# Summing the short conv's three taps on ScalarE and VectorE in place of diagonal matmuls, in a one-layer decoder step on 8 cores

### What is the reference?

```python
D_MODEL, SEQ, CONV_WIDTH = 1024, 2048, 3
def _causal_conv(u, buf, w):
    t = u.shape[1]
    full = jnp.concatenate([buf.astype(u.dtype), u], axis=1)
    y = full[:, 0:t] * w[0]
    for tap in range(1, CONV_WIDTH):
        y = y + full[:, tap:tap + t] * w[tap]
    return y, full[:, t:]
...
    proj = h @ w_in
    b_gate, c_gate, xa, q, k, v, ga, gb = jnp.split(proj, cuts, axis=-1)
    u = c_gate * xa
    uc, new_conv = _causal_conv(u, conv_buf, conv_w)   # depthwise, one weight a channel and tap
    ya = (b_gate * uc) @ w_conv_out
...
    mixed = jax.nn.sigmoid(ga) * ya + jax.nn.sigmoid(gb) * yb
```

### Which lines change?

The diagonals and their matmuls go. ScalarE writes the newest tap's product, from `uext`, in f32 to an accumulator; VectorE adds the two others to it in two passes and then multiplies by B, read from PSUM. B alternates between banks 6 and 7 by group and is held until that product. The accumulators are the buffers of the former B copy and of `ge`. In the list, `cu` now counts as no TensorE work, so the attention's units are spaced by the projections alone.

```diff
-            base.append((("cu",) + steps[s - 1], 3 * sizes[steps[s - 1][1]]))
+            base.append((("cu",) + steps[s - 1], 0))
...
+        acc = [B_all.bitcast(F32), ge_all.bitcast(F32)]
...
 # TensorE
-                        take(6)
-                        proj8(6, n, lambda kc: wv[:, kc, 0, :], lambda kc: hT[:, kc, g0:g0 + n]).then_inc(
+                        take(6 + gi)
+                        proj8(6 + gi, n, lambda kc: wv[:, kc, 0, :], lambda kc: hT[:, kc, g0:g0 + n]).then_inc(
                             S["pe_cB"], tick("pe_cB", ci, j, gi))
-                        held[6] = [("act_cB", (ci, j, gi))]
-                    elif kind_ == "cu":
-                        take(7)
-                        e.wait_ge(S["dve_u"], at("dve_u", ci, j, gi))
-                        e.wait_ge(S["dve_dg"], at("dve_dg", ci, j))
-                        for tap in range(3):
...
-                            ins = e.matmul(ps[:, 7, 0:n], lhsT=dgc[j % 2][:, tap, :], rhs=rhs, start=(tap == 0), stop=(tap == 2))
-                        held[7] = [("dve_cv", (ci, j, gi))]
+                        held[6 + gi] = [("dve_cv", (ci, j, gi))]
...
 # ScalarE
-                    elif kind_ == "cb":
-                        e.wait_ge(S["pe_cB"], at("pe_cB", ci, j, gi))
+                    elif kind_ == "cu":
                         if j > 0:
                             e.wait_ge(S["dve_cv"], at("dve_cv", ci, j - 1, gi))
-                        e.activation(out=B_sb[gi][:, 0:n], in_=ps[:, 6, 0:n], func=AF.Copy)
+                        e.wait_ge(S["dve_u"], at("dve_u", ci, j, gi))
+                        e.activation(out=out, in_=in_, func=AF.Identity, scale=w2)   # acc <- uext * w2
...
                     elif kind_ == "g1":
+                        elif gi == 0:
+                            e.wait_ge(S["dve_cv"], at("dve_cv", ci, 7, 1))
...
 # VectorE
-                            e.tensor_tensor(out=dgc[us][:], in0=ident_b[:].unsqueeze(1).to_broadcast([128, 3, 128]),
-                                            in1=taps.unsqueeze(2).to_broadcast([128, 3, 128]), op=ALU.mult)
...
-                        e.wait_ge(S["pe_cU"], at("pe_cU", ci, j, gi))
-                        e.wait_ge(S["act_cB"], at("act_cB", ci, j, gi))
-                        e.tensor_tensor(out=AR[:, 16 + j, g0:g0 + n], in0=ps[:, 7, 0:n], in1=B_sb[gi][:, 0:n], op=ALU.mult)
+                        e.wait_ge(S["act_acc"], at("act_acc", ci, j, gi))
+                        e.scalar_tensor_tensor(out=accv, in0=taps[1], scalar=wcol[1], in1=accv, op0=ALU.mult, op1=ALU.add)
+                        e.wait_ge(S["dve_u1"], at("dve_u1", ci, j, gi))
+                        e.scalar_tensor_tensor(out=accv, in0=taps[0], scalar=wcol[0], in1=accv, op0=ALU.mult, op1=ALU.add)
+                        e.wait_ge(S["dve_u2"], at("dve_u2", ci, j, gi))
+                        e.wait_ge(S["pe_cB"], at("pe_cB", ci, j, gi))
+                        e.tensor_tensor(out=AR[:, 16 + j, g0:g0 + n], in0=ps[:, 6 + gi, 0:n], in1=acc[gi][:, 0:n], op=ALU.mult)
```

More of the change, by code:

```diff
@@ L136, in order_mid @@
             base.append((("adaG", (j - 5) // 2), 0))
-    base.append((("cu",) + steps[-1], 3 * sizes[1]))
+    base.append((("cu",) + steps[-1], 0))
     for j, gi in steps:
@@ L282 @@
          "d_pn", "d_okc", "d_ovc", "d_vc", "d_kc", "d_ok", "d_ov", "d_oc", "d_of",
-         "pe_ada", "pe_T", "pe_qk", "pe_kwin", "pe_v", "pe_S", "pe_PV", "pe_PT", "act_PT", "pe_low", "pe_cC", "pe_cX", "pe_cB", "pe_cU",
+         "pe_ada", "pe_T", "pe_qk", "pe_kwin", "pe_v", "pe_S", "pe_PV", "pe_PT", "act_PT", "pe_low", "pe_cC", "pe_cX", "pe_cB",
          "pe_g1", "pe_gb", "pe_yb", "pe_mx", "pe_fa", "pe_fv", "pe_dn", "pe_sPV",
-         "act_set", "act_ss", "act_ln", "act_rs", "act_xn", "act_mod", "act_qk", "act_kwin", "act_vwin", "act_P", "act_o", "act_cC", "act_cB",
+         "act_set", "act_ss", "act_ln", "act_rs", "act_xn", "act_mod", "act_qk", "act_kwin", "act_vwin", "act_P", "act_o", "act_cC", "act_acc",
          "act_th", "act_tb", "act_fe", "act_fa", "act_halo", "act_fst", "act_ge",
-         "dve_set", "dve_mod", "dve_hT", "dve_hs", "dve_qk", "dve_v", "dve_M", "dve_nm", "dve_rc", "pool_ps", "pool_sink", "dve_bd", "dve_dg", "dve_u", "dve_cst",
+         "dve_set", "dve_mod", "dve_hT", "dve_hs", "dve_qk", "dve_v", "dve_M", "dve_nm", "dve_rc", "pool_ps", "pool_sink", "dve_bd", "dve_u1", "dve_u2", "dve_u", "dve_cst",
          "dve_cv", "dve_t1", "dve_t2", "dve_mg", "dve_mt", "dve_mx", "dve_fh", "dve_fc2", "dve_fc3", "dve_fg",
@@ L369, in build @@
         C_sb = [sb("C_sb%d" % i, [128, 512], F32) for i in range(2)]
-        B_sb = [sb("B_sb%d" % i, [128, 512], BF16) for i in range(2)]
+        B_all = sb("B_all", [128, 1024], BF16)
         uext = [sb("uext%d" % i, [128, 2 + TC], BF16) for i in range(NUE)]
@@ L375, in build @@
         ahalo = sb("ahalo", [128, NJF, 2], BF16)
-        ge = [sb("ge%d" % i, [128, 512], BF16) for i in range(2)]
+        ge_all = sb("ge_all", [128, 1024], BF16)
         tmp = sb("tmp", [128, 1024], F32)
@@ L379, in build @@
         smx = sb("smx", [128, 2, 4, 4], F32)
-        dgc = [sb("dgc%d" % i, [128, 3, 128], BF16) for i in range(2)]
         cst = sb("cst", [128, 8, 34], F32)
@@ L392, in build @@
         PnT = sb("PnT", [128, 1, 128], BF16)
+        B_sb = [B_all[:, i * 512:(i + 1) * 512] for i in range(2)]
+        ge = [ge_all[:, i * 512:(i + 1) * 512] for i in range(2)]
+        acc = [B_all.bitcast(F32), ge_all.bitcast(F32)]
         t2s = [C_sb[i].bitcast(BF16)[:, 0:512] for i in range(2)]
@@ L748, in mid_stage @@
                         wv = wview(k, 3072, "p (k t n) -> p k t n", k=8, t=3)
-                        take(6)
-                        proj8(6, n, lambda kc: wv[:, kc, 0, :], lambda kc: hT[:, kc, g0:g0 + n]).then_inc(
+                        take(6 + gi)
+                        proj8(6 + gi, n, lambda kc: wv[:, kc, 0, :], lambda kc: hT[:, kc, g0:g0 + n]).then_inc(
                             S["pe_cB"], tick("pe_cB", ci, j, gi))
                         unload(("wcv", ci, j), "pe_cB")
-                        held[6] = [("act_cB", (ci, j, gi))]
-                    elif kind_ == "cu":
-                        j, gi = item[1:]
-                        g0, n, kind = groups[gi]
-                        take(7)
-                        e.wait_ge(S["dve_u"], at("dve_u", ci, j, gi))
-                        e.wait_ge(S["dve_dg"], at("dve_dg", ci, j))
-                        for tap in range(3):
[L761 to L764, removed]
-                            ins = e.matmul(ps[:, 7, 0:n], lhsT=dgc[j % 2][:, tap, :], rhs=rhs, start=(tap == 0), stop=(tap == 2))
-                        ins.then_inc(S["pe_cU"], tick("pe_cU", ci, j, gi))
-                        held[7] = [("dve_cv", (ci, j, gi))]
+                        held[6 + gi] = [("dve_cv", (ci, j, gi))]
                     elif kind_ == "g1":
@@ L1079, in mid_stage @@
                         e.activation(out=C_sb[gi][:, 0:n], in_=ps[:, 2, 0:n], func=AF.Copy).then_inc(S["act_cC"], tick("act_cC", ci, j, gi))
-                    elif kind_ == "cb":
+                    elif kind_ == "cu":
                         j, gi = item[1:]
                         g0, n, kind = groups[gi]
-                        e.wait_ge(S["pe_cB"], at("pe_cB", ci, j, gi))
+                        w2 = vecA[:, CONVCOL + 16 + j:CONVCOL + 17 + j]
                         if j > 0:
                             e.wait_ge(S["dve_cv"], at("dve_cv", ci, j - 1, gi))
-                        e.activation(out=B_sb[gi][:, 0:n], in_=ps[:, 6, 0:n], func=AF.Copy).then_inc(S["act_cB"], tick("act_cB", ci, j, gi))
+                        e.wait_ge(S["dve_u"], at("dve_u", ci, j, gi))
+                        if kind == "p":
+                            out, in_ = acc[gi][:, 0:n], uext[j % 2][:, 2 + g0:2 + g0 + n]
+                        else:
+                            out, in_ = sview(acc[gi][:, 0:n]), ues[:, j, :, 2:10]
+                        e.activation(out=out, in_=in_, func=AF.Identity, scale=w2).then_inc(S["act_acc"], tick("act_acc", ci, j, gi))
                     elif kind_ == "g1":
@@ L1393, in mid_stage @@
                         if gi == 0:
-                            if j >= 2:
-                                e.wait_ge(S["pe_cU"], at("pe_cU", ci, j - 2, 1))
-                            taps = vecA[:, CONVCOL:CONVCOL + 24].rearrange("p (t j) -> p t j", t=3)[:, :, j]
-                            e.tensor_tensor(out=dgc[us][:], in0=ident_b[:].unsqueeze(1).to_broadcast([128, 3, 128]),
-                                            in1=taps.unsqueeze(2).to_broadcast([128, 3, 128]), op=ALU.mult).then_inc(
-                                S["dve_dg"], tick("dve_dg", ci, j))
                             if ci > 0:
@@ L1424, in mid_stage @@
                         g0, n, kind = groups[gi]
-                        e.wait_ge(S["pe_cU"], at("pe_cU", ci, j, gi))
-                        e.wait_ge(S["act_cB"], at("act_cB", ci, j, gi))
```

(19 more changed lines are left out.)

### Where does the old version spend its time?

The page is one execution under the profiler, slowest core; times in us unless marked ns, Lnnn a source line. Parts: engine busy times, 40 slices in busy tenths (PEclk is TensorE's granted clock), DMA queues, the critical chain, the costliest instruction groups (busy, mean ns, idle before and its releaser), DMA issues.

```text
span 1359.9 us, 26567 instructions; the slowest of 8 cores (1333.7 to 1359.9 us)
## 1 busy us (share of the span) xinstructions
PE 1201.8 (88%) x8198; PEld 673.7 (50%) x8328; DVE 674.8 (50%) x1363; ACT 647.6 (48%) x1639; POOL 351.8 (26%) x600
## 2 busy tenths in 40 slices
PE   1688989996999998799999899999988689979996
PEld 1355545653565444455555456554544445435543
DVE  0244544246666235555442756643654542666644
ACT  4345546605555622466563455561354455256622
POOL 1045545410110100455451011001155353011110
PEclk9999999999999998899999999999999799989999
DMA  9888575466898582786544578479799455569773
GB/s 171 151 170 129 103 114 96 78 114 118 126 157 158 119 146 47 152 193 139 91 79 80 92 130 149 81 141 126 112 199 175 79 98 94 101 101 156 110 131 104
DMA packets 79942, 167.04 MB, mean 123 GB/s; under 512 B 37888, under 2 KB 40960, under 8 KB 79616
## 3 DMA queue, kind: packets, MB, share of 16 engines
q0 software_dynamic: 38944, 126.59, 57.9%
q1 hardware_dynamic: 35584, 16.51, 6.4%
q10 hardware_dynamic: 5280, 22.25, 5.2%
HBM read 274.04 MB, written 13.89 MB: 212 GB/s over the span
## 4 chain that ended last, share of the span: by engine, by line
PE 73%; DMA 11%; DVE 5%; ACT 4%; issue 4%; POOL 1%; DVEq 0%; ACTq 0%; SPq 0%; POOLq 0%
PE ps L501 57%; PE ps L874 10%; DMA ring<-wdn_t 3%; DMA ring<-wq_t 3%; ACT xn L1009 2%; DMA ring<-wadaT_t 2%; DMA ring<-wcv_t 2%; PE ps L655 1%; DVE smx L1354 1%; DVE sn L1350 1%; PE ps L623 1%; PE ps L585 1%; DMA PnT<-Pn 1%; ACT sn L910 1%; DMA ring<-wmix_t 1%
## 5 line engine op out<-in xcount | busy, mean ns | idle before, releaser
L501 PE MATMUL ps<-hT,ring 128*128 128x512 bf16 (+2 forms) x4437 | 731.6, 322 | 65.1 <-ACT hT L946 22.0
L501 PEld LDWEIGHTS ps<-hT,ring 128*128 128x128 bf16 x4512 | 411.2, 99 | 358.6 <-issue 95.9
L1009 ACT ACTIVATE xn<-sn,smx,att_sb 128x193 bf16<-128x193 f32 (+1 forms) x272 | 145.1, 537 | 90.0 <-DVE smx L1357 89.7
L874 PE MATMUL ps<-ring,arena 128*128 128x512 bf16 x731 | 164.7, 385 | 12.9 <-DMA ring<-wdn_t 12.0
L1636 POOL TENSOR_SCALAR tmp<-xn,smx 128x192 bf16<-128x192 bf16 (+1 forms) x184 | 135.6, 748 | 9.9 <-DVE smx L1364 9.6
L501 PE MATMUL ps<-arena,ring 128*128 128x512 bf16 (+2 forms) x761 | 127.2, 318 | 2.2 <-DVE gp L1271 1.8
L874 PEld LDWEIGHTS ps<-ring,arena 128*128 128x128 bf16 x748 | 73.8, 99 | 103.1 <-issue 18.3
L1506 DVE SCALAR_TENSOR_TENSOR C_sb<-uext,vecB_sb,C_sb 128x512 f32<-128x512 bf16 (+1 forms) x110 | 70.8, 644 | 98.5 <-ACT C_sb L1120 98.2
L1658 POOL DMA_DIRECT2D ring<-wup_t x66 | 34.9, 529 | 317.4 <-PE ps L501 216.6
L910 ACT ACTIVATE sn<-x 128x1024 bf16<-128x1024 f32 x40 | 42.0, 1050 | 154.1 <-DVE x L1282 133.6
L1111 ACT ACTIVATE uext<-ps 128x512 bf16<-128x512 f32 (+1 forms) x110 | 56.4, 512 | 123.9 <-PE ps L501 123.5
(11 more groups left out here) (132 smaller groups left out, 1090.8 us busy)
## 6 DMA issues: line engine op xcount, KB each, us to landing
ring<-wup_t POOLq DMA_DIRECT2D x66, 512.0 KB, 7.7
ring<-wcv_t POOLq DMA_DIRECT2D x24, 512.0 KB, 9.2
ring<-wg_t POOLq DMA_DIRECT2D x24, 512.0 KB, 5.7
ring<-wdn_t POOLq DMA_DIRECT2D x24, 512.0 KB, 7.7
ring<-wadaT_t POOLq DMA_DIRECT2D x16, 512.0 KB, 13.6
ring<-wq_t POOLq DMA_DIRECT2D x12, 512.0 KB, 13.2
ring<-wcv_t POOLq DMA_DIRECT2D x24, 256.0 KB, 10.5
ring<-wgb_t POOLq DMA_DIRECT2D x12, 512.0 KB, 5.4
```

Source lines behind the costliest of these rows:

```text
L501: ins = e.matmul(ps[:, b, 0:n], lhsT=lhs(kc), rhs=rhs(kc), start=(kc == 0), stop=(kc == 7))
L874: ins = e.matmul(ps[:, tt, 0:512], lhsT=AR[:, jf, tt * 128:(tt + 1) * 128], rhs=wv[:, jf - a, :], start=(jf == 0), stop=(jf == NJF - 1))
L1009: ins = e.activation(out=ex[slot][:, i, 0:hi], in_=sn[slot][:, i, 0:hi], func=AF.Exp, scale=scale, bias=smx[:, slot, 3, i:i + 1], accum_ou ...
```

### How long did it take before?

| | before |
|---|---|
| time, median of 3 (lowest to highest) | 1357.8 us (1356.5 to 1359.0) |
| profiled execution, its own time | 1361.4 us |
| span of its slowest core (core 4) | 1359.9 us |
| spans of all cores | 1333.7 to 1359.9 us |
| PE busy | 1201.8 us, 88% |
| DVE busy | 674.8 us, 50% |
| ACT busy | 647.6 us, 48% |
| POOL busy | 351.8 us, 26% |
| chain that ended last, shares | PE 73%, DMA 11%, DVE 5%, ACT 4%, issue 4% |

### Faster or slower?

The kernel now needs 6.6% more time.

The changed kernel took 1448.2 us (median of 4, 1442.6 to 1452.1) against 1357.2 us before: ratio 1.0658, 95% interval 1.0615 to 1.0702. It is 91 us slower.

What follows compares the result with a forecast made beforehand. The prediction took TensorE to pace, loosely, the middle stage of each chunk. Of about 23 us of tap matmuls removed, about 12 us go back to waits for B's bank, leaving 11 to 13 us: 1346 us, range 1329 to 1367.

Steps and rivals of the forecast that it cites:

- TensorE sets the pace: Middle stage of each chunk: TensorE loosely paces it, and removing 144 tap matmuls takes about 23 us off its queue.
- B's bank is held through three VectorE operations: Conv steps: B's projection waits 1 to 1.5 us for its bank; at half of 24 wide steps, about 12 us lost.
- ScalarE trades one copy for another: ScalarE in the conv steps: one copy is exchanged for another; no size was given.
- Part of the passes fills time in which VectorE waited for ScalarE: Conv steps: some added VectorE passes fit its idle time before ScalarE's copy of C, such as 636.3 to 637.95.
- VectorE gains 35 us of work: VectorE, about half busy: 48 us of added passes less 13 us for 24 diagonals, so 35 us more.
- TensorE stood idle 27 us ahead of the taps: TensorE before its taps: 10.6 us for VectorE's product, 16.7 put to issue; these waits mostly turn up at other matmuls.
- The strongest way to the other side: Wide steps lose 1.3 us to B's bank, narrow 0.3 to late u: 38 us against 23, about 1372; slower 0.25.

### Why was the prediction wrong?

Forecast was a gain of 12 us, 1346 us in a range of 1329 to 1367; measured were 91 us of loss. **The main cause is the place of one ScalarE pass in the order of its work.** The change replaced three diagonal matmuls a conv step by one ScalarE pass (the newest tap) and two VectorE passes. It made ScalarE write the newest tap into the accumulator at a point of its list that, in 26 of 48 steps, lies behind the four exponentials of an attention unit, which themselves wait for VectorE. VectorE's tap passes wait for that write (70.7 us in all), the product with B waits behind them, and B's PSUM bank waits for the product (TensorE: 84.8 us). With that one pass moved ahead of the exponentials, the kernel took 1377.5 us instead of 1448.2: 71 of the 91 us.

- *TensorE sets the pace, so its 144 tap matmuls, 23 us, are the gain.* This first term failed. With 96 of the 144 left out of the kernel before, nothing else changed, it took 1.0046 times its time (interval 1.0012 to 1.0081) in place of the 12 to 16 us less that the term asks for. TensorE was 82 of 86 us busy in such a stretch, which looks like a bound, but the conv steps took 85.8 us in place of 85.3 when 3.3 us of it went. The tap matmuls mostly lay in time in which TensorE would have waited for the copy of C and for VectorE.
- *B's bank is held through three VectorE operations: 1 to 1.5 us at half of the wide steps, 12 us; and ScalarE trades one copy for another, at no cost.* The link was right, its size was off by seven times: 84.8 us in 32 waits, up to 4.9 us. The estimate took the chain from the instant at which VectorE had started its product, and left out that ScalarE's new pass feeds the chain and where that pass stands in ScalarE's order. The diff had it: the pass is issued at `cu`, the old copy at `cb`, and in many steps the exponentials lie between. The Trainium skill (PSUM — Partial Sum Buffer, Engine vs sequencer instructions) says that the queues of ScalarE and VectorE are strictly first in, first out; this trace agrees, with a tap whose input was ready at 656.6 us run at 666.04, after the exponentials. B's bank was not the only way by which the late tap reached TensorE: with B copied out of its bank at once and the tap late, the kernel took 1414.7 us, and TensorE waited 42.2 us for the bank of C instead.
- *Part of the passes fills time in which VectorE waited for ScalarE.* This was right as far as it went. VectorE's waits for the copy of C fell from 62.2 to 11.7 us, but the late tap brought 70.7 us of new ones, and its idle time within the conv steps rose from 135 to 174 us. With the tap early it fell to 113 us: of 33 us more work there, 22 went into idle time.
- *VectorE gains 35 us of work.* It gained 45.0 us of busy time (719.8 less 674.8). A pass takes 0.75, 0.485 and 0.35 us at 512, 256 and 128 columns, 57 us for all 96 of them, where 48 were counted with a mean of 0.5. With 35 of the 57 us taken away, 28 us came back with the late tap; with the early one 14 us by the medians and 7 by the ratios to the kernel before, whose intervals overlap.
- *TensorE stood idle 27 us ahead of the taps, 16.7 of them put down to issue.* That reading adds up two engines: of the 16.7 us, 13.8 are idle time of the weight loads, which overlap the matmuls, and the matmuls themselves waited 13.7 us in all. The forecast time does not rest on it.
- *The strongest way to the other side is 1372 us.* It priced the same bank at 1.3 us a wide step, again without ScalarE's queue, so the whole range missed.
- The new spacing of the attention units, which the prediction did not price, cost 23 us with the late tap (old spacing put back: 1425.5 us) and nothing with the early one (1379.0 against 1377.5 us): it puts exponentials between a conv step and its tap in 26 of 48 steps, where the old spacing does so in 21.

The waits also cost clock. At the same conv step, the eight matmuls of 512 columns behind a wait of 4.18 us took 3.48 us in the changed kernel, and 1.89 us with the early tap, behind a wait of 2.13 us. The granted clock in the two stretches, of the changed kernel (core 5) and of the one with the early tap (core 0):

```profile
677.00:681.00 4.00, 3.88 (x14) 1.28 (x14) 0.73 (x3) 0.00 (x0) 3.14 (x5) 0.57 0.00 0
```

```profile
638.00:641.00 3.00, 2.40 (x16) 0.98 (x16) 1.31 (x4) 1.18 (x4) 1.20 (x3) 1.00 0.42 48
```

0.57 is nearly the lower of the two levels, 1.2 GHz, and 1.00 is 2.4 GHz. Not every long wait was followed by the lower level: behind one of 3.86 us, at 716.82 on the same core of the changed kernel, eight matmuls of 256 columns took 1.03 us, and behind one of 2.85 us on core 0 another eight took 1.87. So the price shows in the sum and not in each wait. The second chunk's conv steps on core 7, in the kernel before, the changed one and the one with the early tap:

```profile
565.78:651.08 85.30, 81.86 (x643) 47.73 (x640) 49.47 (x103) 55.18 (x160) 50.88 (x83) 1.00 0.70 155
```

```profile
594.34:703.92 109.58, 83.15 (x568) 45.13 (x565) 60.60 (x119) 53.28 (x148) 46.50 (x76) 0.89 0.54 120
```

```profile
572.32:661.68 89.36, 76.58 (x576) 43.31 (x573) 61.03 (x119) 52.96 (x149) 48.41 (x76) 0.96 0.66 148
```

Over all three chunks' conv steps on that core PE has 225 fewer matmuls than before and is busy as long (247.9 us against 248.5), because the clock fell to 0.84, 0.89 and 0.86 from 0.97, 1.00 and 0.90. That is why PE busy rose over the whole span, from 1209.1 to 1221.6 us, although work was taken from it. The lower clock is a consequence of the waits and part of their price. The changed kernel and the one with the early tap have the same 8184 matmuls, and PE is busy 1221.6 us with them in the first and 1198.4 us in the second. So about 23 of the 71 us that separate the two are, as an estimate, slower matmuls, and the rest waits.

Open: the 20 us over the kernel before that stay with the early tap. By VectorE's timelines 11 of them lie among the conv steps (292 us against 281) and 7 between the last conv step and the gate stage (31 against 24). Cutting VectorE's passes brought the ratio to the kernel before from 1.0139 to 1.0087 (their intervals overlap), copying B out or spacing the units as before brought nothing. That VectorE's length has a part in it is likely; the last 0.9% is not explained.

### What carries over to other kernels?

When engines walk one interleaved list, a new operation has to be placed and not only priced: look at what stands ahead of it in its own engine's queue, and what that waits for. Put a small operation that feeds a chain ahead of the long ones that wait for another engine. And before counting work taken from the busiest engine as gain, leave a part of it out and time that: here the one that was busy 82 of 86 us did not set the pace.

### What did the runs show of the hardware that was not expected?

The lengths of the new passes, from the changed kernel's view of the tiles that they write (min/median/max in ns):

```profile
L1080 ACT ACTIVATE B_all<-uext,vecA_sb x24: 707/710/717, 93.8 to 1170.2; 128x512 f32<-128x512 bf16 x24
L1426 DVE SCALAR_TENSOR_TENSOR B_all<-uext,vecA_sb,B_all x24: 744/752/790, 94.7 to 1171.8; 128x512 f32<-128x512 bf16 x24
...
L1426 DVE SCALAR_TENSOR_TENSOR ge_all<-uext,vecA_sb,ge_all x16: 476/485/485, 108.5 to 725.3; 128x256 f32<-128x256 bf16 x16
...
L1426 DVE SCALAR_TENSOR_TENSOR ge_all<-ues,vecA_sb,ge_all x8: 341/352/353, 1085.7 to 1174.1; 128x128 f32<-128x128 bf16 x8
```

VectorE's pass is a fixed 0.22 us and 1.04 ns a column (752 less 485 ns over 256 columns); at 16 columns, in the kernel with the passes cut, it took 235 ns, as that line has it. So a pass over 128 columns is mostly its fixed part, and two passes more for a narrow step are dear. ScalarE's pass from the buffer with a scale read from memory takes 710 ns at 512 columns, where its plain copy out of PSUM took up to 598 ns in the kernel before: the trade of one for the other was not even. The Trainium skill (ScalarE: Activation LUTs, What ACT_TABLE_LOAD costs) gives 280 ns and 0.833 ns a column for an activation with one operand of a value per partition, 707 ns at 512 columns as an estimate from it; this trace agrees, with 710.
